# Order of the first loads, splits and projections in the front stage of a hybrid decoder step

### What is the reference?

```python
def _layer_prompt(x, params, slopes):
    (w_in, w_uq, w_uk, w_uv, w_proj_a, w_proj_b, w_out, g_pre, g_post, g_q, g_kv) = params
    B, S, _ = x.shape
    qa, ka, va, za, cq, ckv_raw, kpe_raw, zb, ma, mb = _split_in(rms_norm(x, g_pre) @ w_in)
...
    oa = _combine_groups(outs, lses)
    q_nope, q_pe, c_kv, k_pe = _mla_project(cq, ckv_raw, kpe_raw, jnp.arange(S), w_uq, g_q, g_kv)
    ob = _mla_prompt(q_nope, q_pe, c_kv, k_pe, w_uk, w_uv)
    y = _merge(x, oa, za, ob, zb, ma, mb, w_proj_a, w_proj_b, w_out, g_post)
```

### What does the change do?

The weight requests move from behind the first square to ScalarE's start, behind one small square root. The gain rows and the rotary rows of the own tiles are requested one slot later, the other rotary rows three slots later. The second half of the weight splits and the split of tile 0 go ahead of the third tile's square and norm, and the first projection ahead of the turn of the third tile. The buffers of the tile splits are shared with the dilated weights, and the first dilated block is split inside the front stage.

```diff
@@ -132,16 +132,16 @@
 
 
 def stage_front(nc, t, keep):
-    xT, cqT, ckvT, ckvS, ident, gates, graw = (
-        keep[n] for n in ("xT", "cqT", "ckvT", "ckvS", "ident", "gates", "first_raw"))
+    xT, cqT, ckvT, ckvS, ident, gates, graw, xd = (
+        keep[n] for n in ("xT", "cqT", "ckvT", "ckvS", "ident", "gates", "first_raw", "xd"))
     with ExitStack() as ctx:
         m = Mem(nc, ctx, "front")
         xin = [m.sb(f"xin{b}", [P, D]) for b in range(2)]
         xn = [m.sb(f"xn{b}", [P, D]) for b in range(2)]
-        xd = [[m.sb(f"xd{b}_{h}", [P, KC, P], F32R) for b in range(2)] for h in ("hi", "lo")]
         g = m.sb("g_rows", [P, D])
         eps = m.sb("eps", [P, 1])
         stat = [m.sb(f"stat{b}", [P, 4]) for b in range(2)]
+        woken = m.sb("woken", [P, 1])
         scratch = m.sb("scratch", [P, QL + KL])
         both = m.sb("w", [P, KC, 2, LAT], F32R)
         w = [both[:, :, h, :] for h in range(2)]
@@ -161,7 +161,7 @@
 
 
         raw = gates[:, :, :].rearrange("p j n -> p (j n)")[:, 0:KC * LAT].rearrange("p (c n) -> p c n", c=KC)
-        ident_in, g_in, consts = m.sem("ident_in"), m.sem("g_in"), m.sem("consts")
+        ident_in, g_in, consts, rest_in = m.sem("ident_in"), m.sem("g_in"), m.sem("consts"), m.sem("rest_in")
         x_in = [m.sem(f"x_in{b}") for b in range(2)]
         w_in = [m.sem(f"w_in{b}") for b in range(KC // 2)]
         gw_in = [m.pool_sem(f"gw_in{b}") for b in range(2)]
@@ -237,13 +237,21 @@
                     sp.dma_start(xin[i % 2][0:rows_of(i), :], t["x"][at_of(i):at_of(i) + rows_of(i), :])\
                         .then_inc(x_in[i % 2], 16)
 
+                def rope_rows(first, last, landed):
+                    sp.dma_start(cs[:, first:last, :, :], t["rope_rows"][first * P:last * P]
+                                 .rearrange("(i p) s r -> p i s r", p=P)).then_inc(landed, 16)
+
                 def constants():
+
                     sp.dma_start(gkv[:, :], t["g_kv"].partition_broadcast(P)).then_inc(consts, 16)
                     sp.dma_start(gq[:, :], t["g_q"].partition_broadcast(P)).then_inc(consts, 16)
+                    rope_rows(OWN_TILES[0], OWN_TILES[-1] + 1, consts)
+
+                def other_constants():
                     whole = TOK // P
-                    sp.dma_start(cs[:, 0:whole, :, :],
-                                 t["rope_rows"][0:whole * P].rearrange("(i p) s r -> p i s r", p=P)).then_inc(consts, 16)
-                    sp.dma_start(cs[0:TOK - whole * P, whole, :, :], t["rope_rows"][whole * P:TOK]).then_inc(consts, 16)
+                    rope_rows(0, OWN_TILES[0], rest_in)
+                    rope_rows(OWN_TILES[-1] + 1, whole, rest_in)
+                    sp.dma_start(cs[0:TOK - whole * P, whole, :, :], t["rope_rows"][whole * P:TOK]).then_inc(rest_in, 16)
 
                 load(0)
                 sp.dma_start(g[:, :], t["g_pre"].partition_broadcast(P)).then_inc(g_in, 16)
@@ -269,8 +277,10 @@
                 def body(i):
                     if i + 2 < TILES:
                         load(i + 2)
-                    if i == 0:
+                    if i == 1:
                         constants()
+                    if i == 3:
+                        other_constants()
                     if 0 <= i - STATS < TILES and full(i - STATS):
                         store_nat(i - STATS)
                     if 0 <= i - STORE < TILES:
@@ -297,6 +307,7 @@
             @block.scalar
             def _(act):
                 act.wait_ge(eps_set, 1)
+                act.activation(woken[:, :], eps[:, :], ACT.Sqrt)
 
                 def square(i):
 
@@ -380,6 +391,12 @@
                         act.dma_start(raw[:, c:c + 2, :], t["w_in"][c * P:(c + 2) * P, C_CQ:C_CQ + LAT]
                                       .rearrange("(c p) n -> p c n", p=P)).then_inc(w_in[c // 2], 16)
 
+                def first_high():
+
+                    act.wait_ge(keep["first_in"][0], 16)
+                    act.wait_ge(pj_ready, TILES)
+                    act.activation(xd[0][0][:, :, :], graw[0][:, :, :], ACT.Copy).then_inc(keep["first_hi"], 1)
+
                 def body(i):
                     if FULL <= i - STATS < TILES:
                         cross_terms(i - STATS)
@@ -387,23 +404,28 @@
                         turned_out(i - STORE)
                     for j in gates_in(i - 1, 1):
                         gate_out_of(j)
+                    if i == 2:
+                        for c in range(4, KC):
+                            split_weights(c)
+                        high(0)
                     if i < TILES:
                         square(i)
-                    if i == 0:
-                        load_weights()
-                    if i in (1, 2):
-                        for c in range(4 * i - 4, 4 * i):
+                    if i == 1:
+                        for c in range(4):
                             split_weights(c)
                     if i == GATE_SLOT - 1:
                         gate_high(0)
                         gate_high(1)
-                    if 0 <= i - SPLIT < TILES:
+                    if 0 < i - SPLIT < TILES:
                         high(i - SPLIT)
                     if 0 <= i - STATS < TILES:
                         latent_stats(i - STATS)
                     for j in gates_in(i, 0):
                         gate_out_of(j)
-
+                        if j == GATES - 2:
+                            first_high()
+
+                load_weights()
                 each_slot(body)
 
             @block.vector
@@ -441,7 +463,9 @@
                     b, r = i % 2, slice(0, rows_of(i))
                     keys = keys_of(i)
                     if i == 0:
-                        dve.wait_ge(consts, 64)
+                        dve.wait_ge(consts, 48)
+                    if i == FULL:
+                        dve.wait_ge(rest_in, 48)
                     dve.wait_ge(lrooted, i + 1)
                     some = 0 if full(i) else 1
                     dve.reciprocal(lstat[b][r, 4 + some:6], lstat[b][r, 2 + some:4]).then_inc(linverted, 1)
@@ -474,25 +498,35 @@
                         if j + 2 < GATES:
                             gate_low(j + 2)
 
+                def first_low():
+                    dve.wait_ge(keep["first_hi"], 1)
+                    dve.tensor_tensor(xd[1][0][:, :, :], graw[0][:, :, :], xd[0][0][:, :, :].bitcast(F32), ALU.subtract)\
+                        .then_inc(keep["first_lo"], 1)
+
                 def body(i):
                     if FULL <= i - STATS < TILES:
                         key_sums(i - STATS)
                     next_gate_low(i - 1, 1)
+                    if i == 2:
+                        for c in range(4, KC):
+                            split_weights(c)
+                        low(0)
                     if i < TILES:
                         norm(i)
-                    if i in (1, 2):
-                        for c in range(4 * i - 4, 4 * i):
+                    if i == 1:
+                        for c in range(4):
                             split_weights(c)
                     if i == GATE_SLOT - 1:
                         gate_low(0)
                         gate_low(1)
-                    if 0 <= i - SPLIT < TILES:
+                    if 0 < i - SPLIT < TILES:
                         low(i - SPLIT)
                     if 0 <= i - STATS < TILES:
                         latents(i - STATS)
                     next_gate_low(i, 0)
 
                 each_slot(body)
+                first_low()
 
             @block.tensor
             def _(pe):
@@ -545,13 +579,15 @@
                     last.then_inc(gate_ready, 1)
 
                 def body(i):
+                    if i == PROJECT:
+                        project(0)
                     if 0 <= i - TURN_X < TILES:
                         turn(i - TURN_X)
                     if 0 <= i - TURN < TILES:
                         turn_latents(i - TURN)
                     for j in gates_in(i, 0):
                         gate(j)
-                    if 0 <= i - PROJECT < TILES:
+                    if 0 < i - PROJECT < TILES:
                         project(i - PROJECT)
                     for j in gates_in(i, 1):
                         gate(j)
@@ -580,7 +616,7 @@
         m = Mem(nc, ctx, "dil")
         RAWS = 4
         raw = keep["first_raw"] + [m.sb(f"raw{b}", [P, KC, P]) for b in range(2, RAWS)]
-        w = [[m.sb(f"w{b}_{h}", [P, KC, P], F32R) for h in ("hi", "lo")] for b in range(2)]
+        w = [[keep["xd"][h][b] for h in range(2)] for b in range(2)]
 
         q = [m.sb(f"q{b}", [P, UNITS, 2, UQ]) for b in range(2)]
         kT = [m.sb(f"kT{b}", [P, max(KV_BLOCKS) * P]) for b in range(2)]
@@ -602,7 +638,7 @@
         raw_in = [m.sem(f"raw_in{b}") for b in range(RAWS)]
         sigmoid, silu = m.sem("sigmoid"), m.sem("silu")
         bias_in = [m.sem(f"bias_in{b}") for b in range(2)]
-        w_hi, w_lo, zeroed = m.sem("w_hi"), m.sem("w_lo"), m.sem("zeroed")
```

(5 more changed lines are left out.)

### What did one profiled run look like?

How to read it: one execution, slowest core, us unless ns; L and a number is a source line. 1 busy time by engine, 2 the same in 40 slices (tenths; PEclk the granted TensorE clock), 3 DMA queues, 4 the chain that set the end, 5 groups by cost and what they waited for, 6 DMA issues and landing times. The chain is left out here.

```text
span 794.0 us, 12944 instructions; the slowest of 8 cores (780.5 to 794.0 us)
## 1 busy us (share of the span) xinstructions
PE 707.9 (89%) x4764; PEld 636.0 (80%) x4764; DVE 409.4 (52%) x931; ACT 346.1 (44%) x763; POOL 183.7 (23%) x196
## 2 busy tenths in 40 slices
PE   1699999989999999999999848999999899595996
PEld 1689999879999998999999725887888689454782
DVE  2667575332332334445445455688887532525543
ACT  3677675443423224343443343656555434103422
POOL 0111111210010101111121136555554532001340
PEclk9999999999999999999999967999999856688999
DMA  8646544484526432875343143011114100077711
GB/s 209 185 139 185 166 136 111 111 237 99 164 83 180 118 105 71 221 160 137 100 128 81 27 139 107 1 54 55 48 54 160 60 1 0 8 185 187 238 54 54
DMA packets 70774, 90.44 MB, mean 114 GB/s; under 512 B 9754, under 2 KB 55698, under 8 KB 70406
## 3 DMA queue, kind: packets, MB, share of 16 engines
q1 hardware_dynamic: 63624, 57.11, 26.5%
q0 software_dynamic: 6000, 30.80, 14.1%
q10 hardware_dynamic: 1088, 1.70, 0.7%
HBM read 84.31 MB, written 16.30 MB: 127 GB/s over the span
## 5 line engine op out<-in xcount | busy, mean ns | idle before, releaser
L107 PE MATMUL dil_J<-early_xT_hi,dil_w_hi 128*128 128x260 f32 (+5 forms) x480 | 160.2, 334 | 3.2 <-DVE dil_w_lo L934 3.2
L108 PE MATMUL dil_J<-early_xT_lo,dil_w_hi 128*128 128x260 f32 (+5 forms) x480 | 149.4, 311 | 0.0
L109 PE MATMUL dil_J<-early_xT_hi,dil_w_lo 128*128 128x260 f32 (+5 forms) x480 | 149.3, 311 | 0.0
L107 PEld LDWEIGHTS dil_J<-early_xT_hi,dil_w_hi 128*128 128x128 f32 x480 | 90.5, 188 | 7.0 <-DVE dil_w_lo L934 3.4
L108 PEld LDWEIGHTS dil_J<-early_xT_lo,dil_w_hi 128*128 128x128 f32 x480 | 90.5, 189 | 3.5
L109 PEld LDWEIGHTS dil_J<-early_xT_hi,dil_w_lo 128*128 128x128 f32 x480 | 90.3, 188 | 1.9
L1410 POOL TENSOR_TENSOR mla_p_lo<-mla_p,mla_p_hi 128x512 fp32r<-128x512 f32 (+1 forms) x64 | 71.4, 1122 | 74.5 <-ACT mla_p_hi L1500 70.3
L107 PE MATMUL front_gp<-early_xT_hi,front_w 128*128 128x260 f32 x192 | 56.1, 292 | 2.2 <-ACT all_gates L374 2.2
L729 POOL DMA_DIRECT2D scr_oa<-dil_rec x22 | 14.1, 643 | 181.8 <-DVE dil_rec L976 181.8
L131 POOL DMA_DIRECT2D early_raw<-in_w_in x26 | 23.3, 896 | 138.0 <-DVE front_w L469 114.1
L109 PE MATMUL front_gp<-early_xT_hi,front_w 128*128 128x260 f32 x192 | 54.5, 284 | 0.0
(11 more groups left out here) (313 smaller groups left out, 1872.5 us busy)
## 6 DMA issues: line engine op xcount, KB each, us to landing
early_raw<-in_w_in POOLq DMA_DIRECT2D x26, 512.0 KB, 4.7
dil_raw<-in_w_in SPq DMA_DIRECT2D x18, 512.0 KB, 4.5
front_xin<-in_x SPq DMA_DIRECT2D x16, 512.0 KB, 5.0
early_raw<-in_w_in SPq DMA_DIRECT2D x16, 512.0 KB, 4.6
out_oraw<-in_w_out SPq DMA_DIRECT2D x8, 512.0 KB, 5.0
out_win_sample<-in_state_win POOLq DMA_DIRECT2D x2, 1984.0 KB, 12.6
mla_window<-scr_hs SPq DMA_DIRECT2D x12, 256.0 KB
mla_window<-in_state_win SPq DMA_DIRECT2D x9, 256.0 KB
```

The source lines that it names most:

```text
L107: pe.matmul(out, w[0], x[0], start=first, stop=False)
L108: pe.matmul(out, w[0], x[1], start=False, stop=False)
L109: return pe.matmul(out, w[1], x[0], start=False, stop=last)
```

### How long did it take before?

| | |
|---|---|
| times of three runs | 799.93 us median (795.97 to 845.15) |
| profiled execution, span of its slowest core | 795.82 us, 794.0 us (core 2) |
| TensorE busy, mean granted clock of core 2 | 707.9 us (89%), 0.945 |
| VectorE, ScalarE, GpSimd busy | 409.4, 346.1, 183.7 us |
| TensorE waits before turning tiles, for the split of an earlier tile | 12.7 us in 2 waits, the longest 11.2 |
| VectorE, subtraction of one 128x1024 block | 1.23 us |
| data moved until 45 us | 8.45 MB, 188 GB/s in the mean |

### Faster or slower?

Change in run time: -1.3%.

| | before | changed |
|---|---|---|
| median of 20 runs | 799.29 us | 790.90 us |
| lowest and highest | 793.78, 845.15 | 782.70, 796.33 |
| ratio, 95% interval | | 0.9869, 0.9845 to 0.9894 |
| first projection matmul, mean of the 8 cores (earliest and latest) | 28.8 us (26.0 to 30.9) | 24.2 us (23.6 to 25.1) |
| first gate matmul | 52.1 us | 49.7 us |

The kernel is faster by 1.3% (1.1 to 1.6), some 10.5 us of 799.

A forecast was written before the change was run, and what follows sets the result against it. It took TensorE to be starved by loading at the start and full from 60 us on. Start 9.4 us plus seam 2.3 us gave 11.7 us off 796 to 800 us: forecast 787 us, range 780 to 794.

The forecast's parts named there:

- the start: Front stage, up to the first projection: it begins 9.4 us earlier, and this moves everything behind it forward.
- the seam: Boundary to the dilated stage: with the first pair split ahead, TensorE's first matmul starts with the others, 2.3 us earlier.
- the prediction's own rule: Whole kernel: the summed gain of 11.7 us, set against records before of 796 to 800 us, gives about 787 us.
- The first projection at 19.5 us: Front stage: 3.3 MB in by 14 us, then splits 1.85, PSUM copy 1.0, subtraction 1.2; projection near 19.5, not 28.91 us.
- the third tile leaves the way: Front stage: the third tile no longer precedes the first projection and has 5 us of projection to arrive behind.
- Weights requested first: Kernel start: weights requested near 2.3 us instead of 7.24 us, part of the earlier first projection.
- The strongest counter-case: Start: 1.7 MB of weights delay gain rows and second tile, cancelling the splits' gain; clock takes the rest; about 801 us.

### Why was the prediction right, and in which steps it was not?

**Direction and size.** The forecast was a gain of 11.7 us to 787 us, within 2%. Measured were 790.9 us and a ratio of 0.9869 (0.9845 to 0.9894), 8.5 to 12.4 us. The time is inside the forecast range, but two of the terms were wrong, in opposite directions: the start was put at 9.4 us and is worth 3.5, the seam was put at 2.3 and is worth 3.7. Summed as measured they give 7.2 us, 792 us by the prediction's own rule. That the time came nearer to 787 is in part luck, as the slowest core gained some 3 us for which no term accounts.

**The main cause.** Two waits of TensorE were shortened: the one ahead of the first projection, which began 4.6 us earlier, and the one at the seam (the block boundary to the dilated stage), 3.4 us before and 0.9 after in the mean of the cores. TensorE is nearly full behind both (20.00 of 20 us from 60 to 80 us), and from the first gate matmul to the last it takes 113.0 us, as before it took 112.9. With the seam part alone (the first dilated block split inside the front stage) the kernel took 0.9923 of the time before, and the mean of its cores fell by 3.7 us; with the start part alone 0.9917, and 5.2 us. In the traces the start is worth 3.5 us at the first gate matmul (52.7 us in the mean of three kernels with the old start, 49.2 of two with the new one) and the seam 3.7 us (from the last gate matmul to latent attention 297.1 us in two kernels with the split behind the boundary, 293.4 in five with it ahead). These 7.2 us lie near the fall of the cores' mean, 788.3 to 780.5 us. The one pair of profiled executions, before and changed, shows less: the first gate matmul 2.4 us earlier and latent attention 5.6 us earlier.

**The first projection at 19.5 us: the step that failed.** The prediction took 3.3 MB to be in by 14 us, from rates between 188 and 330 GB/s, and counted 4.05 us of work behind that: the second half of the weight splits, a copy and a subtraction. (These add up to 18.05 us; 1.45 us of its 19.5 stand in no term.) The projection began at 24.2 us in the mean of the cores: 4.6 us earlier, not 9.4. Both terms were too small. The loads took until 17 us: the trace has 199 GB/s in the mean of the first 17 us on core 2, which are 3.4 MB, and the second tile landed at 16.7 us. The 330 GB/s were reached in single stretches of about 1 us (231 to 326 GB/s in steps of 1 us from 9 to 17 us), not in fortieths of the span, which are 19.9 us long; the mean of the first 17 us before the change on the same core, 218 GB/s, gives 15.1 us for 3.3 MB, and the 188 GB/s give 17.6. And behind the landing stood 8.2 us of work on every core, not 4.05: the program puts all eight weight splits behind the second tile's square and norm, and VectorE's side of them, which the prediction left out, takes 4.10 us, with the norm ahead of it and the subtraction behind it. What the change did do is shorten this way from 17.9 us to 8.2 in the mean, while the second tile came 5.1 us later (16.0 us instead of 10.9). That the third tile leaves the way, and arrives behind the projection without a wait, held.

**Weights requested first.** The prediction counted on their request at 2.3 us; it came at 0.9 us, instead of 7.2, and was worth nothing in the mean. With the request put back behind the first square and all else as changed, the gain rows landed at 7.2 us instead of 13.3 and the last weights at 22.2 instead of 18.5 on core 2, and the first projection began at 24.0 us against 24.2. The strongest counter-case, that the weights would delay the gain rows and the second tile, did happen (8.9 us to 13.3 us for the first norm); in the mean it cost what the earlier weights gave back. The early square root left one table load of 1.28 us on ScalarE, at 0.75 us, where there had been two behind the first tile's landing; both are off the path: the root was ready at 7.1 us, and the norm waited for the gain rows until 13.3. The Trainium skill, page "ScalarE: Activation LUTs", section "What ACT_TABLE_LOAD costs", has 1283 ns for the load; the trace agrees with its 1.28 us.

**What was lost behind the projection's start.** The prediction let the start's gain move on unchanged. From the first projection to the first gate matmul it took 23.2 us before and 25.5 after, so that of 4.6 us 2.4 were left there; in the mean of the kernels with either start 5.4 us became 3.5. One part is the third tile's turn, 0.9 us, which moved from ahead of the projection to behind it. The other is the projection itself: 11 to 17 of its 24 matmuls took 0.55 us instead of 0.35, and all 24 took 6.4 to 7.3 us; before, where the third tile's turn ran directly ahead of it, 3 to 9 did, and it took 5.3 to 6.1. With the wait ahead of it filled by turns that nothing reads it took 4.6 to 5.0 us. With the third tile turned first again it began 2.8 us later, and the first gate matmul came only 1 to 2 us later.

**The seam, 2.3 us: mis-sized.** The prediction priced only TensorE's wait there. It measured 3.7. The wait fell from 3.2 us to 0.8 on core 2 as forecast. The rest is the clock: behind waits of 3.2 to 4.4 us TensorE's granted clock stood at 0.50, the lower level, on five of eight cores, and 24 matmuls took 5.5 to 5.7 us instead of 3.1. With that wait filled and not shortened, these matmuls ran at 1.00 on all eight cores, and up to the last dilated projection it took 1.6 us less (up to latent attention 0.8 less). The Trainium skill, page "TensorE: Matmul & The Clock Gate", section "HAM oscillation — how this bites in real kernels", says that waits between bursts let the clock fall so that the next burst starts slow. The trace agrees on five cores of before, and on all eight when only the start was changed; on three cores of before the clock stayed up behind waits of 3.2 to 3.4 us.

**What stays open.** The slowest core gained 8.5 to 12.4 us and the mean of the cores 7.8. The cores of one execution lie some 9 to 24 us apart, and they part behind 456 us, where each loses clock at its own times (before, all eight reach latent attention within 5.0 us of each other and end within 13.5); in the changed kernel the slowest core lay 7.0 us above the mean, before 8.2 to 9.3. Whether the change has a part in that is not shown. With the start part alone the cores' mean fell by 5.2 us, and latent attention began only 3.0 us earlier in the trace. With the seam's wait merely filled the slowest core also gained more (0.85%) than the trace accounts for (0.2%). Nor was it isolated how much of the start's gain is due to the splits ahead of the third tile and how much to the later rotary rows.

### What carries over to other kernels?

At a start that is bound by loading, divide the bytes that must be in by the mean rate of the trace, not by its best slices; here, moving one request ahead only moved the wait to another tile. Then follow the program order of every engine from the last landing to the first long work, VectorE's too: here that way was 8.2 us where 4.05 were counted. Splitting the weights that land before the second tile ahead of that tile's square and norm would be the next step; no run shows what it is worth. A short wait of TensorE costs more than its length where the clock falls behind it: price it with the slow matmuls that follow, and look at every core, as one core may not show it. When a wait is shortened at the start, follow the gain to the next fixed mark (here the first gate matmul) before adding it to the sum.

### What did the runs show that was not expected?

- Waits of 3.2 to 4.4 us at the seam left the clock up on three cores and brought it to 0.50 on five in one execution of one program; waits of 0.7 to 1.1 us in the changed kernel left it up for the first 24 matmuls on all eight. Elsewhere a wait of 1.77 us was followed by the fall and one of 2.02 us was not. With the seam alone, one core waited 2.05 us, began its projection fast (0.29 us a matmul) and fell to 0.45 us from the ninth matmul to the twenty-first: the clock can drop when the engine is already at work again.
- In the changed kernel's profiled execution the granted clock read 0.81 on cores 4 to 7 and 1.00 on cores 0 to 3 from 172 to 178 us, with TensorE busy for 6.00 of these 6 us on core 7 as on core 0, so not behind a wait. Up to the last dilated projection these four cores took 282.2 to 282.5 us, the others 281.4 to 281.6. What lowered it is not shown.
- In the first 30 us the matmuls of 128x416 took 0.55 us while the granted clock was shown as 1.00 for that stretch on most cores (core 6 of before shows 0.50 from 18 to 30 us). There the clock has to be read from the matmuls' own durations.
- The same loads requested in two orders (gain rows at 13.3 or 7.2 us, last weights at 18.5 or 22.2 us on core 2) gave the same first projection within 0.2 us in the mean of the cores, but a spread of 1.5 us in the one and of 4.8 us in the other.
